# Turning the expert stage's matrices on TensorE instead of VectorE

## The chip, the cores and the metric

The program runs on one core of one Trainium2 chip. The metric is the device time of one execution in microseconds (us); 1 ns is a thousandth of that. The core's engines work in parallel, each through its own list of instructions, and meet only at semaphores: TensorE (PE in the profile; its weight loads are listed as PEld), VectorE (DVE), ScalarE (ACT), GpSimd (POOL), and SyncE (SP), which here only starts transfers from memory.

## What is computed

The program is a decoder of two layers over 256 tokens of 1024 numbers in float32. The change lies in its last part, the mixture of experts of the second layer. Of eight experts each token takes its two best ones. An expert multiplies a token's 1024 numbers by two matrices of 1024 x 3584, combines the results, and multiplies by a third of 3584 x 1024:

```python
def swiglu(x, w_gate, w_up, w_down):
    return (jax.nn.silu(x @ w_gate) * (x @ w_up)) @ w_down

def run_block(args):            # one expert, with the tokens that chose it
    tok, e = args
    xb = x_pad[tok]
    return swiglu(xb, w_gate[e], w_up[e], w_down[e])

y = jnp.zeros((T + 1, D), f32).at[slot_tok].add(
    yb.reshape(n_slots, D).astype(f32) * slot_gate[:, None])   # gate weight, then back to the tokens' rows
```

## The kernel before

The expert stage runs over items. An item is one expert with up to 96 of its tokens (`CAP`), and this input has 8 of them. Items 0 to 6 are written out (the first as `peeled`), and on ScalarE and VectorE the rest runs in a loop.

Weights come in blocks of 2 MB, each in one of seven slots of on-chip memory, so that up to six are ahead of the one in use. An item has 21 blocks. The 3584 hidden columns are cut into four chunks c = 0 to 3; the first three have two halves, the last (`LAST`) one. The order of an item's blocks is gate 0, up 0 (two blocks each), gate 1, up 1, down 0, gate 2, up 2, down 1 (two each), gate 3, up 3 (one each), down 2 (two), down 3 (one). TensorE works them off in this order (`run_item`), and SyncE refills a slot when the block in it is used (`block_used`).

A block is 8 calls of `by_tokens` (line 2365). The tokens are the stationary operand, 32 at a time, and the weights stream past them. The array is split into four column groups of 32: three hold one third of the 96 tokens each, over 384 weight columns (line 2368), and the fourth takes the remaining 128 columns for each third in turn (line 2370). A float32 matmul leaves two records in the trace.

After up c, VectorE multiplies silu(gate) by up into `H` (line 1648, semaphore `H_done`), with tokens on the partitions (hidden columns of the fourth group are on the last 32). The down blocks need H turned, hidden columns on the partitions. `turn_hidden` (line 1624) does this on VectorE in 16 instructions for each chunk, every one of which turns 32 x 32 squares (line 1629), and signals `HT_done`, for which TensorE waits ahead of down c.

A matrix of zeros and ones, `mine`, says which token is in which of an item's 96 places. `turn_mine` (line 1616) turns it in 12 such instructions, and ScalarE copies the result into `mineT` (line 967). Ahead of an item, `gather` (line 2337) multiplies tokens by such a matrix to collect them, for two items at once after items 0, 2 and 4 and for one after items 6 and 7; it stands behind up 3. After an item, its output Y is split into `Yhi` and `Ylo` on VectorE (lines 1612 and 1614), `scatter` (line 2352) multiplies both by `mineT` into banks 6 and 7, and VectorE adds the result to `htok`, each token weighted with its gate `gnow` (line 1594). The two scatters of an item stand inside the next item, behind gate 0 and the first block of up 0.

## Time and profile before

| | |
|---|---|
| median of 3 runs | 1592.28 us (1591.04 to 1592.41) |
| the profiled execution | 1591.04 us, of which the span of instructions is 1589.1 us |
| TensorE busy | 1491.6 us, 94% of the span |
| VectorE busy | 648.5 us, 41% |
| ScalarE busy | 277.2 us, 17% |
| expert stage | from about 652 us to the end |
| the turns on VectorE in it | line 1629: 142.0 us and 34.5 us; line 1621: 22.7 us |

How to read it: busy times of the engines overlap, so they don't add up to the span. The chain of waits goes back from the last instruction to whatever released each step, and its shares do add up: TensorE has 87% of it, 36% at line 2370 and 19% at line 2368, the two lines of `by_tokens`. A record of a matmul is longer than the distance to the next one, since matmuls are pipelined; the cadence is read from the starts. PEclk is the clock granted to TensorE: 1.0 is 2.4 GHz and 0.5 is 1.2 GHz.

### The profile page before, as it was taken

Reading aid. Unit: us, or ns where it says so; the run is one execution under the profiler, and the core shown is the slowest. Engines: PE = TensorE matmul, PEld = TensorE weight load, DVE = VectorE, ACT = ScalarE, POOL = GpSimd, SP = SyncE. Lnnn points to the kernel's source line nnn. Section 1 sums busy time; section 2 is a strip of 40 time slices with the busy share of each in tenths; the row PEclk is TensorE's granted clock in tenths of the full one; section 3 lists DMA queues with packets and bytes.
Section 4 is the critical chain, followed back from the end, with each engine's and each line's share of the span. In section 5 each row is a group of like instructions: output and inputs, shape, how many; then the busy total and the mean of one; then the engine's idle time right before and its main releaser. Section 6 shows DMA issues by size and latency. Waiting matters only on the chain.

```text
span 1589.1 us, 46789 instructions
## 1 busy us (share of the span) xinstructions
PE 1491.6 (94%) x21833; PEld 1418.5 (89%) x21833; DVE 648.5 (41%) x1486; ACT 277.2 (17%) x472; POOL 19.0 (1%) x21
## 2 busy tenths in 40 slices
PE   7898999997946889899999999999999999999997
PEld 6667999997934778899999999999999999999996
DVE  6933554447477641342142222322333223323323
ACT  3324443434234201200100000000001000001001
POOL 0000000000000210000000000000000000000000
PEclk9999999999966999799999999999999999999998
DMA  9131554463400008399999999999999999999980
GB/s 317 40 131 54 212 212 169 151 223 116 159 1 0 3 15 319 113 390 401 366 370 405 392 385 383 371 394 405 379 394 383 363 399 406 376 401 382 363 333 29
DMA packets 135653, 425.24 MB, mean 268 GB/s; under 512 B 9786, under 2 KB 12964, under 8 KB 135332
## 3 DMA queue, kind: packets, MB, share of 16 engines
q1 hardware_dynamic: 133536, 420.59, 69.6%
q8 instruction: 173, 2.83, 0.7%
q10 hardware_dynamic: 1924, 1.64, 0.4%
q14 instruction: 20, 0.16, 0.0%
HBM read 421.18 MB, written 1.05 MB: 266 GB/s over the span
## 4 chain that ended last, share of the span: by engine, by line
PE 87%; DVE 10%; ACT 2%; issue 1%; DMA 0%; SPq 0%; DVEq 0%; ACTq 0%
PE bank L2370 36%; PE bank L2368 19%; PE bank L1992 5%; PE bank L1994 5%; PE bank L1993 5%; PE bank L1967 2%; PE bank L1736 1%; PE bank L2347 1%; PE bank L1980 1%; PE bank L1902 1%; PE bank L1985 1%; DVE xnT L1008 1%; PE bank L2356 1%; PE bank L2200 1%; PE bank L2185 1%
## 5 line engine op out<-in xcount | busy, mean ns | idle before, releaser
L2370 PE MATMUL bank<-ring,yT 128*32 128x128 f32 x5760 | 635.5, 273 | 0.0
L2368 PE MATMUL bank<-ring,yT 128*32 128x384 f32 x5760 | 631.3, 489 | 1.1 <-ACT yT L934 1.1
L2370 PEld LDWEIGHTS bank<-ring,yT 128*32 128x32 f32 x5760 | 627.6, 110 | 0.0
L2370 PE MATMUL bank<-ring,arena 128*32 128x128 f32 x2304 | 255.6, 273 | 0.0
L2368 PE MATMUL bank<-ring,arena 128*32 128x384 f32 x2304 | 255.1, 490 | 0.0
L2370 PEld LDWEIGHTS bank<-ring,arena 128*32 128x32 f32 x2304 | 251.1, 110 | 0.0
L1994 PE MATMUL bank<-arena_r,ring_r 128*128 128x256 f32 x688 | 193.8, 282 | 0.0
L1629 DVE STREAM_TRANSPOSE arena<-arena 32x192 f32<-32x192 f32 x384 | 142.0, 370 | 124.5 <-PE bank L2370 119.4
L2368 PEld LDWEIGHTS bank<-ring,yT 128*32 128x32 f32 x5760 | 182.0, 108 | 6.4 <-issue 5.1
L1648 DVE TENSOR_TENSOR arena<-arena,bank 128x384 f32<-128x384 f32 x56 | 28.9, 551 | 310.4 <-PE bank L2370 285.9
L1992 PE MATMUL bank<-arena_r,ring_r 128*128 128x256 f32 x528 | 147.9, 280 | 1.3 <-DVE arena_r L1249 1.3
L1993 PE MATMUL bank<-arena_r,ring_r 128*128 128x256 f32 x528 | 147.2, 279 | 0.0
L961 ACT ACTIVATE arena<-bank 128x384 f32<-128x384 f32 x56 | 24.9, 489 | 694.7 <-PE bank L2370 694.7
L1236 DVE TENSOR_TENSOR ring_r<-ring,ring_r 128x2048 fp32r<-128x2048 f32 (+1 forms) x46 | 98.7, 2152 | 89.5 <-ACT ring_r L729 89.4
L1994 PEld LDWEIGHTS bank<-arena_r,ring_r 128*128 128x128 f32 x688 | 130.8, 190 | 0.0
L1992 PEld LDWEIGHTS bank<-arena_r,ring_r 128*128 128x128 f32 x528 | 99.2, 188 | 1.7 <-issue 1.4
L729 ACT ACTIVATE ring_r<-ring 128x2048 fp32r<-128x2048 f32 (+1 forms) x46 | 82.7, 1802 | 95.0 <-PE bank L1994 89.3
L1993 PEld LDWEIGHTS bank<-arena_r,ring_r 128*128 128x128 f32 x528 | 99.1, 188 | 0.1
L2368 PEld LDWEIGHTS bank<-ring,arena 128*32 128x32 f32 x2304 | 65.0, 108 | 0.4
L1594 DVE SCALAR_TENSOR_TENSOR arena<-bank,arena 128x512 f32<-128x512 f32 x32 | 22.5, 746 | 97.2 <-PE bank L2357 97.2
L1992 PE MATMUL bank<-yT_r,ring_r 128*128 128x256 f32 x160 | 46.8, 293 | 8.9 <-DVE arena_r L1242 5.5
L1736 PE MATMUL bank<-xnT,ring 128*128 128x256 f32 x192 | 45.6, 398 | 8.0 <-DVE arena L1206 5.7
(450 smaller groups left out, 1364.7 us busy)
## 6 DMA issues: line engine op xcount, KB each, us to landing
ring<-in_moe_w_gate SPq DMA_DIRECT2D x56, 2048.0 KB, 10.6
ring<-in_moe_w_up SPq DMA_DIRECT2D x56, 2048.0 KB, 10.7
ring<-in_moe_w_down SPq DMA_DIRECT2D x56, 2048.0 KB, 10.7
ring<-in_ffn_w_gate SPq DMA_DIRECT2D x5, 2048.0 KB, 8.1
ring<-in_ffn_w_up SPq DMA_DIRECT2D x5, 2048.0 KB, 7.8
ring<-in_ffn_w_down SPq DMA_DIRECT2D x5, 2048.0 KB, 7.8
ring<-in_o_w_in SPq DMA_DIRECT2D x5, 2048.0 KB, 7.9
ring<-in_e_w_in SPq DMA_DIRECT2D x4, 2048.0 KB, 16.6
```

The costliest lines, as they stand in the source:

```text
L729: act_.activation(pair(h, src.shape[1])[0], src, ACT.Copy).then_inc(sem("hi_done"), 1)
L961: last = act_.activation(MO["silu"][:, FM * i:FM * i + FM], bank[i][:, 0:FM], ACT.Silu)
L1236: v.tensor_tensor(lo, src, hi.bitcast(f32), SUB).then_inc(sem("lo_done"), 1)
L1629: last = v.transpose(to[QUAD[b], :, 32 * a:32 * a + 32], Hc[QUAD[a], 0:to.shape[1], 32 * b:32 * b + 32])
L1648: last = v.tensor_tensor(MO["H"][:, s_], MO["silu"][:, s_], bank[2 + i][:, 0:FM], MUL)
L1736: last = pe_.matmul(dst(i)[0:width, :], w[:, k, i * P:i * P + width], xnT[:, k, :], start=(k == 0), stop=(k == KD - 1))
L1967: last = pe_.matmul(half(bank[2 + i // 2], i), view(n + i // 4)[:, k, (i % 4) * P:(i % 4) * P + P], yT[:, k, :], start=(k == 0), stop=(k = ...
L1992: pe_.matmul(dst, w[0], x[0], start=start, stop=False, skip_group_check=True)
L1993: pe_.matmul(dst, w[1], x[0], start=False, stop=False, skip_group_check=True)
L1994: return pe_.matmul(dst, w[0], x[1], start=False, stop=stop, skip_group_check=True)
L2368: pe_.matmul(b[QUAD[m], 0:FM], x(m), w[:, 0:FM], start=start, stop=stop, skip_group_check=True)
L2370: last = pe_.matmul(b[QUAD[3], P * m:P * m + P], x(m), w[:, FM:FB], start=start and m == 0, stop=stop, skip_group_check=True)
```

## The change

Both turns move to TensorE. `turn_hidden` becomes 6 transposes of 128 x 128 (3 for the last chunk) against the identity matrix into banks 6 and 7, and a new function `ht_copy` on ScalarE copies them to `ht`. TensorE issues the turn of chunk c - 1 behind the first block of gate c, and that of chunk 3 behind up 3 and the gather. `turn_mine` becomes two transposes of 128 x 96 into bank 7, and two matmuls of one column, which put each place's gate weight beside it; ScalarE copies both. With the gate weight known for each place (`gslot`), VectorE applies it when Y is split, and the addition to `htok` is a plain one. The gather waits once, for `H_done`, ahead of its first matmul, instead of for `moe_silu` and `H_done` ahead of its last four and its last two columns of tiles.

```diff
--- before.py
+++ after.py
@@ -356,7 +356,7 @@
 
     MOE_LAYOUT = [("xtok", NT * D), ("htok", NT * D), ("xhi", NT * D), ("ht", 2 * FM), ("onehot", 2 * NT * CAP),
                                ("mine", NT * CAP), ("mineT", T), ("silu", 2 * FM), ("H", 2 * FM),
-                               ("Y", D), ("Yhi", D), ("Ylo", D), ("gnow", 2), ("gfin", D), ("router", KD * NE),
+                               ("Y", D), ("Yhi", D), ("Ylo", D), ("gnow", 2), ("gslot", 1), ("gfin", D), ("router", KD * NE),
                                ("lg", NT * NE), ("e1", NT * NE), ("e2", NT * NE), ("t16", NT * NE),
                                ("sel", NT * NE), ("gate", NT * NE), ("rank", NT * NE), ("m12", 16),
                                ("cnt", 4 * NE), ("oh", ITEMS * NE), ("ohx", ITEMS * NE),
@@ -375,9 +375,6 @@
     xg = yT_flat[:, 0:2 * KD * CAP].rearrange("p (k s) -> p k s", k=KD)
     ht = [x.rearrange("p (j s) -> p j s", j=3) for x in (
         MO["ht"][:, 0:FM], MO["ht"][:, FM:2 * FM], yT_flat[:, 2 * KD * CAP:2 * KD * CAP + FM])]
-    mineT0 = arena[:, MOFF["oh"]:MOFF["oh"] + T]
-    htc = MO["ht"].rearrange("p (j s) -> p j s", s=P)
-    Hc = MO["H"].rearrange("p (j s) -> p j s", s=P)
     GATHER_BANKS = [1, 3, 0, 2]
     PAIRED = NE - 2
 
@@ -944,6 +941,13 @@
                 last = act_.activation(MO["Y"][QUAD[m], FB + FM:D], bank[5][QUAD[3], P * m:P * m + P], ACT.Copy)
             last.then_inc(sem("Y_copied"), 1)
 
+        def ht_copy(it, c):
+
+            act.wait_ge(sem("HT_done"), NWC * it + c + 1)
+            for i in range(halves(c)):
+                last = act_.activation(flat(ht[i if c < LAST else 2]), bank[6 + i][:, 0:FM], ACT.Copy)
+            last.then_inc(sem("ht_copied"), 1)
+
         act.wait_ge(sem("work_ready"), 1)
         act.wait_ge(sem("gather_done"), 1)
         gather_copy()
@@ -954,6 +958,8 @@
                 y_main(it)
             for j, (kind, c, x) in enumerate(expert_blocks):
                 if kind == "gate" and x == halves(c) - 1:
+                    if c:
+                        ht_copy(it, c - 1)
                     act.wait_ge(sem("block_used"), NEB * it + j + 1)
                     if c or not peeled:
                         act.wait_ge(sem("H_done"), NWC * it + c)
@@ -964,7 +970,9 @@
                 act.wait_ge(sem("gather_done"), gathers_by(it + 1))
                 gather_copy(next_items(it))
             act.wait_ge(sem("mineT_done"), it + 1)
-            act_.activation(mineT[0:CAP, :], mineT0[0:CAP, :], ACT.Copy).then_inc(sem("mineT_copied"), 1)
+            act_.activation(mineT[0:CAP, :], bank[7][0:CAP, 0:T], ACT.Copy)
+            act_.activation(MO["gslot"][0:CAP, :], bank[7][0:CAP, T:T + 1], ACT.Copy).then_inc(sem("mineT_copied"), 1)
+            ht_copy(it, LAST)
 
         act.sem_inc(sem("Y_copied"), 1)
         run_item(0, peeled=True)
@@ -1590,8 +1598,8 @@
 
         def add_scattered(t, b, done):
             for i in range(2):
-                x = htok[:, t, 512 * i:512 * i + 512]
-                last = v.scalar_tensor_tensor(x, bank[b + i][:, :], MO["gnow"][:, t:t + 1], x, MUL, ADD)
+                last = v.tensor_tensor(htok[:, t, 512 * i:512 * i + 512], htok[:, t, 512 * i:512 * i + 512],
+                                       bank[b + i][:, :], ADD)
             last.then_inc(done, 1)
 
         onehots(0, 1)
@@ -1606,29 +1614,14 @@
                 last = v.tensor_copy(MO["Y"][QUAD[m], FM:FB], bank[4][QUAD[3], P * m:P * m + P])
             last.then_inc(sem("Y_side"), 1)
             dve.wait_ge(sem("Y_side"), n)
+            dve.wait_ge(sem("mineT_copied"), n)
+            g = MO["gslot"][0:CAP, :]
             for i in range(2):
                 y, hi, lo = (x[0:CAP, FB * i:FB * i + FB] for x in (MO["Y"], Yhi, Ylo))
                 dve.wait_ge(sem("Y_copied"), 2 * n + i)
-                v.tensor_scalar(hi, y, 1.0, None, MUL).then_inc(sem("Yhi_ready"), 1)
+                v.tensor_scalar(hi, y, g, None, MUL).then_inc(sem("Yhi_ready"), 1)
                 dve.wait_ge(sem("Yhi_ready"), 2 * n + i)
-                v.tensor_tensor(lo, y, hi.bitcast(f32), SUB).then_inc(sem("Ylo_ready"), 1)
-
-        def turn_mine():
-
-            for a in range(4):
-                for b in range(CAP // 32):
-                    to = mineT0[QUAD[b], :].rearrange("s (t p) -> s t p", t=NT)[:, :, 32 * a:32 * a + 32]
-                    last = v.transpose(to, mine[QUAD[a], :, 32 * b:32 * b + 32])
-            last.then_inc(sem("mineT_done"), 1)
-
-        def turn_hidden(c):
-
-            for a in range(4):
-                for b in range(4):
-                    to = htc if c < LAST else ht[2]
-                    last = v.transpose(to[QUAD[b], :, 32 * a:32 * a + 32],
-                                       Hc[QUAD[a], 0:to.shape[1], 32 * b:32 * b + 32])
-            last.then_inc(sem("HT_done"), 1)
+                v.scalar_tensor_tensor(lo, y, g, hi.bitcast(f32), MUL, SUB).then_inc(sem("Ylo_ready"), 1)
 
         def run_item(it, peeled=False):
             if not peeled:
@@ -1651,18 +1644,11 @@
                     if next_items(it):
                         onehots(it + 1, next_items(it))
                     for t in range(NT):
-                        v.tensor_copy(MO["gnow"][:, t:t + 1], gatep[:, t, bass.ds(it, 1)])
+                        v.tensor_scalar(mine[:, t, :], C("time")[:, 0:CAP], slotp[:, t, bass.ds(it, 1)], None,
+                                        ALU.is_equal)
                     for t in range(NT):
-                        last = v.tensor_scalar(mine[:, t, :], C("time")[:, 0:CAP], slotp[:, t, bass.ds(it, 1)], None,
-                                               ALU.is_equal)
+                        last = v.tensor_copy(MO["gnow"][:, t:t + 1], gatep[:, t, bass.ds(it, 1)])
                     last.then_inc(sem("mine_ready"), 1)
-                    dve.wait_ge(sem("mine_ready"), it + 1)
-                    turn_mine()
-                if kind == "up" and x == halves(c) - 1:
-                    if 0 < c < LAST:
-                        dve.wait_ge(sem("block_used"), NEB * it + expert_blocks.index(("down", c - 1, 1)) + 1)
-                    dve.wait_ge(sem("H_done"), NWC * it + c + 1)
-                    turn_hidden(c)
 
         run_item(0, peeled=True)
         for it in range(1, NE - 1):
@@ -2334,14 +2320,10 @@
                                       stop=(t == 1))
             last.then_inc(sem("gather_done"), 1)
 
-        def gather(n, filled):
+        def gather(n):
 
             w = n * CAP
             for k in range(KD):
-                if k == KD - 4:
-                    pe.wait_ge(sem("moe_silu"), filled)
-                if k == KD - 2:
-                    pe.wait_ge(sem("H_done"), filled)
                 for t in range(NT):
                     for i, part in enumerate((mhi, mlo)):
                         last = pe_.matmul(bank[GATHER_BANKS[k // 2]][:, (k % 2) * w:(k % 2) * w + w],
@@ -2380,6 +2362,28 @@
 
             o = place_of(it) + 32 * m
             return xg[:, k, o:o + 32]
+
+        def turn_hidden(it, c):
+
+            pe.wait_ge(sem("H_done"), NWC * it + c + 1)
+            if c:
+                pe.wait_ge(sem("ht_copied"), NWC * it + c)
+            else:
+                pe.wait_ge(sem("scattered"), NT * it + NT)
+            for i in range(halves(c)):
+                for j in range(3):
+                    o = FM * i + j * P
+                    last = pe_.transpose(bank[6 + i][:, j * P:j * P + P], MO["H"][:, o:o + P], ident)
+            last.then_inc(sem("HT_done"), 1)
+
+        def turn_mine():
+
+            for t in range(NT):
+                pe_.transpose(bank[7][0:CAP, t * P:t * P + P], mine[:, t, :], ident)
+            for t in range(NT):
+                last = pe_.matmul(bank[7][0:CAP, T:T + 1], mine[:, t, :], MO["gnow"][:, t:t + 1], start=(t == 0),
+                                  stop=(t == NT - 1))
+            last.then_inc(sem("mineT_done"), 1)
 
         def run_item(it, peeled=False):
             for j, (kind, c, x) in enumerate(expert_blocks):
@@ -2395,7 +2399,7 @@
                 if kind == "up" and x == 0 and (c or not peeled):
                     pe.wait_ge(sem("H_done"), NWC * it + c)
                 if kind == "down" and x == 0:
-                    pe.wait_ge(sem("HT_done"), NWC * it + c + 1)
+                    pe.wait_ge(sem("ht_copied"), NWC * it + c + 1)
                 pe.wait_ge(loaded, count)
                 for k in range(nk):
                     for i in range(n // FB):
@@ -2411,16 +2415,22 @@
                 if kind == "gate" and c == 0 and x == 1 and not peeled:
                     pe.wait_ge(sem("Yhi_ready"), 2 * it + 1)
                     pe.wait_ge(sem("Ylo_ready"), NT * it)
-                    pe.wait_ge(sem("mineT_copied"), it)
-                    pe.wait_ge(sem("scattered"), NT * it)
                     scatter(0)
                 if kind == "up" and c == 0 and x == 0 and not peeled:
                     pe.wait_ge(sem("scattered"), NT * it + 1)
                     scatter(1)
-                if kind == "up" and c == LAST and next_items(it):
-                    pe.wait_ge(sem("onehot_ready"), gathers_by(it + 1))
-                    pe.wait_ge(sem("mlo_ready"), 1)
-                    gather(next_items(it), NWC * it + c + 1)
+                if kind == "gate" and c and x == 0:
+                    turn_hidden(it, c - 1)
+                if kind == "up" and c == LAST:
+                    if next_items(it):
+                        pe.wait_ge(sem("onehot_ready"), gathers_by(it + 1))
+                        pe.wait_ge(sem("mlo_ready"), 1)
+                        pe.wait_ge(sem("H_done"), NWC * it + c + 1)
+                        gather(next_items(it))
+                    pe.wait_ge(sem("mine_ready"), it + 1)
+                    pe.wait_ge(sem("ht_copied"), NWC * it + c)
+                    turn_mine()
+                    turn_hidden(it, c)
 
         pe.sem_inc(sem("scatter_done"), NT)
         run_item(0, peeled=True)
@@ -2432,7 +2442,6 @@
                 run_item(it)
         pe.wait_ge(sem("Yhi_ready"), 2 * n_items + 1)
         pe.wait_ge(sem("Ylo_ready"), NT * n_items)
-        pe.wait_ge(sem("mineT_copied"), n_items)
         for t in range(NT):
             scatter(t, 6 - 6 * t)
 
```

TensorE in item 0, from the last call of the first block of gate 1 on, before. `ring` holds the weights, `yT` the tokens; each row is a matmul with the partitions and columns that it writes.

```order
L2368 MATMUL bank<-ring,yT 32x384 x3
L2370 MATMUL bank<-ring,yT 32x128 x3
L2368 MATMUL bank<-ring,yT 32x384 [waits slot3_loaded]
L2368 MATMUL bank<-ring,yT 32x384 x2
L2370 MATMUL bank<-ring,yT 32x128 x3
```

The same place with the change; `con` is the identity and `arena` holds H.

```order
L2350 MATMUL bank<-ring,yT 32x384 x3
L2352 MATMUL bank<-ring,yT 32x128 x3
L2376 MATMUL bank<-con,arena 128x128 [waits scattered,H_done]
L2376 MATMUL bank<-con,arena 128x128 x5
L2350 MATMUL bank<-ring,yT 32x384 [waits slot3_loaded]
L2350 MATMUL bank<-ring,yT 32x384 x2
```

Six transposes over the full width of the array now stand between two blocks of 32-wide matmuls; the same happens behind gate 2 and gate 3.

TensorE in item 0 behind up 3, before: the gather (`arena_r`) and the first of down 2.

```order
L2347 MATMUL bank<-arena_r 128x192 [waits mlo_ready,onehot_ready]
L2347 MATMUL bank<-arena_r 128x192 x15
L2347 MATMUL bank<-arena_r 128x192 [waits moe_silu]
L2347 MATMUL bank<-arena_r 128x192 x7
L2347 MATMUL bank<-arena_r 128x192 [waits H_done]
L2347 MATMUL bank<-arena_r 128x192 x7
L2368 MATMUL bank<-ring,arena 32x384 [waits slot6_loaded,HT_done]
```

With the change:

```order
L2329 MATMUL bank<-arena_r 128x192 [waits H_done,mlo_ready,onehot_ready]
L2329 MATMUL bank<-arena_r 128x192 x31
L2382 MATMUL bank<-con,arena 96x128 [waits ht_copied,mine_ready]
L2382 MATMUL bank<-con,arena 96x128
L2384 MATMUL bank<-arena 96x1 x2
L2376 MATMUL bank<-con,arena 128x128 [waits ht_copied,H_done]
L2376 MATMUL bank<-con,arena 128x128 x2
L2350 MATMUL bank<-ring,arena 32x384 [waits slot6_loaded,ht_copied]
```

The wait for H moves ahead of all 32 matmuls of the gather, and seven instructions follow them.

ScalarE in item 0 and the start of item 1, before (line 961 is silu, 934 the gathered tokens, 967 mineT, 941 the output Y):

```order
L961 ACTIVATE arena<-bank 128x384 x7
L934 ACTIVATE yT<-bank 128x384 x4
L967 ACTIVATE arena_r<-arena 96x256
L941 ACTIVATE arena<-bank 96x384
L942 ACTIVATE arena<-bank 96x384
```

With the change (line 967 is silu, 948 the new copy of the turned H, 931 the gathered tokens, 973 and 974 mineT and the gate weights, 938 Y):

```order
L967 ACTIVATE arena<-bank 128x384 x2
L948 ACTIVATE arena<-bank 128x384 x2
L967 ACTIVATE arena<-bank 128x384
L931 ACTIVATE yT<-bank 128x384 x4
L973 ACTIVATE arena_r<-bank 96x256
L974 ACTIVATE arena<-bank 96x1
L948 ACTIVATE yT<-bank 128x384
L938 ACTIVATE arena<-bank 96x384
```

The copy of a chunk's turned H goes ahead of the silu of the next chunk, and the last one behind the gathered tokens and mineT.

## Rows read from the trace of the kernel before

**Rows 1.** The page: span, granted clock and DMA share in 40 slices.
```profile
span 1589.1 us, 46789 instructions
PEclk9999999999966999799999999999999999999998
DMA  9131554463400008399999999999999999999980
```

**Rows 2.** Waits, 640 to 1560 us: waiter, releaser, total us, times, longest.
```profile
DVE arena L1648 <- PE bank L2370: 285.9, 26, 17.2
PEld bank L2368 <- issue: 5.1, 14, 0.4
PE bank L2368 <- ACT yT L934: 1.1, 1, 1.1
```

**Rows 3.** Waits of the queue that starts the transfers, whole span.
```profile
SPq L497 <- PE bank L2370: 820.5, 161, 41.5
```

**Rows 4.** The page, DMA issues: count, KB each, median us from issue to landing.
```profile
ring<-in_moe_w_down SPq DMA_DIRECT2D x56, 2048.0 KB, 10.7
```

**Rows 5.** Windows: length; busy (records) of PE, PEld, DVE, ACT, POOL; clock, DMA, GB/s.
```profile
794.72:805.06 10.34, 10.34 (x199) 10.34 (x191) 6.87 (x18) 0.00 (x0) 0.00 (x0) 1.00 0.93 345
826.16:836.64 10.48, 10.48 (x201) 10.48 (x198) 5.79 (x16) 0.13 (x1) 0.00 (x0) 1.00 1.04 395
...
794.72:907.28 112.56, 112.56 (x2033) 111.26 (x2028) 34.75 (x98) 5.09 (x13) 0.00 (x0) 1.00 1.01 391
907.28:1023.73 116.45, 116.45 (x2065) 114.85 (x2059) 35.62 (x103) 6.72 (x17) 0.00 (x0) 1.00 1.00 381
```

**Rows 6.** Timeline of TensorE: transposes of 128 x 128, each its own row.
```profile
49.10 0.27 PE L1796 MATMUL bank<-con,arena 128*128 128x128 f32 x1
...
49.76 0.27 PE L1796 MATMUL bank<-con,arena 128*128 128x128 f32 x1
```

**Rows 7.** Timeline: eight transposes in one row, in another stage.
```profile
643.12 1.95 PE L2308 MATMUL bank<-con,hT 128*128 128x128 f32 x8
```

**Rows 8.** Windows at those transposes and ahead of the second ones.
```profile
48.50:52.00 3.50, 2.67 (x28) 1.93 (x22) 3.47 (x5) 2.69 (x5) 0.00 (x0) 1.00 0.00 0
...
631.70:635.30 3.60, 3.59 (x32) 3.60 (x33) 0.00 (x0) 0.00 (x0) 0.00 (x0) 0.98 0.00 0
...
643.10:645.20 2.10, 1.97 (x9) 1.57 (x9) 1.58 (x9) 0.69 (x2) 0.00 (x0) 0.50 0.00 0
```

**Rows 9.** The chain of waits around a scatter and a gather: start, us.
```profile
893.57 0.55 PE bank L2370 x5
894.11 0.43 PE bank L2356
894.54 0.23 PE bank L2357
...
895.24 0.25 PE bank L2368
...
980.47 3.75 PE bank L2347 x32
```

**Rows 10.** Timeline of SyncE around the end of an item: starts of transfers.
```profile
894.14 7.02 SPq L497 DMA_DIRECT2D ring<-in_moe_w_down  x2
907.28 5.61 SPq L497 DMA_DIRECT2D ring<-in_moe_w_gate  x2
```

**Rows 11.** Timeline of VectorE: the product H of chunk 3 beside a gather.
```profile
980.57 0.55 DVE L1648 TENSOR_TENSOR arena<-arena,bank 128x384 f32<-128x384 f32 x1 [4.42 <-PE bank L2370]
```

**Rows 12.** Groups by line and shape, from 600 us on: busy us, mean ns.
```profile
L1594 DVE SCALAR_TENSOR_TENSOR arena<-bank,arena 128x512 f32<-128x512 f32 x32 | 22.5, 746 | 97.2 <-PE bank L2357 97.2
...
L1612 DVE TENSOR_SCALAR arena_r<-arena 96x512 fp32r<-96x512 f32 x16 | 6.7, 420 | 0.5
...
L1656 DVE TENSOR_SCALAR arena<-con,arena 128x96 f32<-128x96 f32 x16 | 3.5, 260 | 0.0
...
L1227 DVE TENSOR_TENSOR hT<-hT,bank 128x512 f32<-128x512 f32 x4 | 2.8, 688 | 27.3 <-PE bank L1967 27.3
```

## The prediction, made before the changed kernel was run

> **What bounds the kernel now.** The slices of the page come first [rows 1]: from the eighteenth slice on the DMA engines are as busy as they can be and TensorE has its full clock, so the expert stage could be bound by either. The waits decide it [rows 2]. Over 920 us of this stage TensorE's matmuls wait once for ScalarE, 1.1 us, at its very start, and its weight loads have 5.1 us of "issue" in 14 pieces, two for each later item, which are its two scatters. No wait for a weight transfer is listed. VectorE waits 285.9 us for TensorE at one line alone. The queue that starts the transfers waits for TensorE 820.5 us in 161 waits [rows 3]: a slot is refilled when TensorE has used it. A transfer lands 10.7 us after its issue [rows 4], and the block that it brings is needed six blocks later. A block lasts 10.48 / 2 = 5.24 us [rows 5], so 31 us, and some 20 us of cover are left. TensorE sets the pace, and whatever is put into its list there is paid in full.
>
> How long an item takes: 112.56 us without a gather, 116.45 us with one [rows 5]. The difference of 3.89 us is what the gather's 32 matmuls cost; the chain has them at 3.75 us [rows 9].
>
> **What goes.** VectorE's turns, some 20 us in an item. They lie in its idle time: TensorE never waits for them [rows 2], so their removal is worth nothing. Nothing is late in their place either.
>
> **The turn of H on TensorE.** 21 transposes an item: 6 behind the first block of gates 1, 2 and 3, and 3 behind up 3. The trace has the same operation, 128 x 128 of float32 against the identity, one record each. At full clock the starts at 49.10 and 49.76 lie six apart, 0.11 us each [rows 6], with the clock at 1.00 [rows 8]. Another row has eight in 1.95 us, 0.24 each [rows 7], but at a clock of 0.50 [rows 8]. In the expert stage the clock is 1.00 [rows 5], so I take 0.11; 0.24 is kept for a rival. Six cost 0.66 us.
>
> Each group also interrupts the 32-wide matmuls. What an interruption costs is read at the scatter, which does the same. On the chain its first matmul takes 0.43 us where a later one takes 0.23, and the first step after it takes 0.25 where a pass of the fourth column group takes 0.55 / 5 = 0.11 [rows 9]. So 0.20 + 0.14 = 0.34 us over its own work. The starts of transfers say the same from outside: the two blocks with a scatter in them take 6.65 us (894.14 to 894.14 + 7.02 - 0.37 = 900.79, 0.37 being one issue) and 6.49 us (to 907.28) [rows 10], which is 1.41 and 1.25 us over 5.24, against 4 x 0.23 = 0.92 of matmul. That is 0.33 to 0.49 of interruption. The gather has less: 3.89 - 3.75 = 0.14 beside what its own 3.75 holds. I take 0.35, with ends at 0.15 and 0.6. A group of six is then 1.0 us, 24 groups 24.2 us.
>
> The Trainium skill ("TensorEngine Tiling (Array Packing)", Tiling Modes, Key Properties) says that changing the tiling mode drains TensorE, and under its Restrictions that float32 transposes can't run in column tiling, so that every turn must pay it. The 0.34 us agrees. If nothing were drained, the 27 added interruptions (24, and 3 behind up 3 where no gather stands) would be free and the sum 9.5 us smaller.
>
> The waits in front of these groups cost nothing. H is done one block before its turn (its product takes 0.55 us [rows 11] for each half, the block 5.24), and so is the copy of the turn before. Behind a turn, ScalarE has the rest of gate c and all of up c before down c - 1 needs its copy. At gate 3 the copy of two halves stands ahead of the silu, about 1 us each; up 3 covers both with 5.24 us.
>
> **Behind up 3.** Two transposes for `mine`, 0.22. Two float32 matmuls of one column, two records each. The nearest row is a stretch of nothing but matmuls of 8 columns, 32 in 3.59 us [rows 8], 0.112 each, so 0.45 for four. Three transposes of H, 0.33. Together 1.0 us. Five items have a gather, so no further interruption. But now the whole gather waits for H. It began at 980.47 [rows 9]; the product of H started at 980.57 and takes 0.55 [rows 11], so TensorE stands still until 981.12 and a semaphore later: 0.65 to 0.85 us, taken as 0.75. Before, the wait stood ahead of the last two tiles, 24 x 0.117 = 2.8 us into the gather, and was met. Five times 1.75 is 8.75 us. The three items without a gather (1, 3, 5) pay 1.0 + 0.35, and their first 0.67 us (`mine`) cover the wait for H: 4.05 us. The last copy on ScalarE, behind the gathered tokens and mineT, has 10.5 us of down 2 as cover.
>
> **The end of the program.** After the last item nothing lies beside the split of Y. The two multiplications by 1.0 (512 columns, 420 ns) become multiplications by a column of numbers; one with such a column takes 260 ns for 96 columns [rows 12]. From these two I can't say whether it is slower for 512: 0 to 0.3 us each. Against it, the additions to `htok` go from 746 ns to that of a plain one, 688 ns [rows 12], three on the path. Net -0.2 to +0.45, taken as +0.1. In the items all this has 10 us of cover.
>
> **Sum.** 24.2 + 8.75 + 4.05 + 0.1 = 37.1 us. Against the profiled execution, 1591.04 us, that is 1628.1. It lies 1.24 us under the median of the runs, so I forecast 1629 us, 2.3% more. With 0.15 per interruption and 0.65 per wait the sum is 31.1, with 0.6 and 0.85 it is 44.6.
>
> **Rivals.**
> The clock falls. In the stage ahead of the experts it was 0.98 during matmuls of 8 columns, and 0.50 in the stretch with eight transposes a few us later [rows 8]. If the turns pulled it down, 184 transposes at 0.24 instead of 0.11 add 24 us and 32 records of the one-column matmuls at twice 0.112 another 3.6: 1657 us, and more if the blocks behind them are caught too. Against it: the transposes around 49 us ran at 1.00 [rows 8], and here each group is 0.7 us between blocks of 5 us at 1.00 [rows 5]. 5%.
> A page's rule would have it so. The Trainium skill ("TensorE: Matmul & The Clock Gate", Part 4: PE-mode transpose) says that the full clock doesn't engage for transposes, as they don't count as busy time in the same way. One of the two stretches agrees, the other doesn't.
>
> The transfers set the pace after all, and the added work lies in their shadow: 1592 us. For it: a DMA share of 1.00 to 1.04 at 390 GB/s [rows 5]. Against it: no wait of TensorE for them, and items with a gather are longer by the gather's full 3.89 us, which a transfer-bound stage would have swallowed. 3%.
>
> VectorE's turns slow TensorE's reads, and their removal pays. They keep VectorE busy 142.0 + 34.5 + 22.7 = 199 us. To be worth 37 us, TensorE would have to be 19% slower beside them than elsewhere; from there on the change is a gain, and at 25% it would be 1629 - 50 = 1579 us. Against it: two blocks with 6.87 us of VectorE beside them took 10.34 us, two with 5.79 us took 10.48 [rows 5]. 3%.
>
> **How the numbers follow.** The forecast has 89%. Its own sum reaches from 31 to 45 us, so 1623 to 1637. Its terms come from other instructions (a transpose after a 32-wide matmul is nowhere in the stage), so I let the range reach to 1618 below and to 1645 above, where a partly slower clock would put it; the rivals stay outside. A measurement of this kernel tells about 0.2%, 3 us, from no change. Faster 0.03, same 0.03, slower 0.94.
>
> **What would show it.** In the changed profile: 21 transposes an item at line 2376, 0.11 us apart, at a granted clock of 1.00; items without a gather near 112.6 + 3 x 1.0 + 1.35 = 117.0 us and with one near 116.45 + 3 x 1.0 + 1.75 = 121.2 us; TensorE waiting 0.75 us for the product H ahead of each gather, five times; VectorE in the stage down to a third of its busy time; TensorE still with no wait for transfers. The forecast is wrong if transposes lie 0.2 us or more apart, if an interruption costs far from 0.35 us, if TensorE waits at `ht_copied`, or if blocks without any turn in them change their 5.24 us.

## The result and the profile after

The changed kernel takes 1632.68 us (median of 4, 1629.67 to 1633.81) against 1591.66 us for the kernel before beside it: a ratio of 1.025, 95% interval 1.0238 to 1.0264. The profiled execution takes 1628.5 us with a span of 1626.6 us, 37.5 us more span than before [rows 1].

The page of the changed kernel, with the busy times of the engines and the same slices as in [rows 1]:

```profile
span 1626.6 us, 46697 instructions
...
PE 1524.2 (94%) x22049; PEld 1440.0 (89%) x22049; DVE 449.4 (28%) x878; ACT 301.3 (19%) x536; POOL 19.0 (1%) x21
...
PEclk9999999999957898999999999999999999999998
DMA  9131655363200044699999998999999999998980
```

VectorE lost 199 us of busy time (648.5 to 449.4), and the program still grew by 37.5 us: nothing had been waiting for its turns. The slices of the expert stage show nothing else, since one of them is 41 us long.

Waits of the changed kernel from 640 to 1600 us (waiter, releaser, total us, times, longest):

```profile
ACT arena L948 <- PE bank L2376: 560.9, 24, 26.1
...
PEld bank L2350 <- issue: 10.7, 46, 0.4
...
PEld bank L2376 <- issue: 4.8, 24, 0.2
...
PE bank L2329 <- DVE arena L1641: 3.9, 5, 0.8
```

TensorE still waits for no transfer. New are five waits of 0.8 us for the product H ahead of a gather, and an "issue" gap at each of the 24 groups of transposes. It never waits for ScalarE's copy (line 948); ScalarE waits for it.

The chain of waits of the changed kernel, around the turn of chunk 2 and the end of up 3 in item 1 (start, us, what):

```profile
868.45 0.55 PE bank L2352 x5
868.99 0.81 PE bank L2376 x6
869.80 0.25 PE bank L2350
...
875.27 0.57 DVE arena L1641
875.88 0.55 PE bank L2376 x3
876.43 0.25 PE bank L2350
```

Six transposes take 0.81 us and the first step after them 0.25 where a pass takes 0.11: 0.95 us for a group, the same shape as the scatter had [rows 9]. In an item without a gather the product H is on the chain for a moment (875.27): `mine` covers its wait nearly, and not quite.

Item lengths are read best from the copy of Y on ScalarE, which starts when an item ends. In the kernel before these starts lie 112.57 us apart where the item has no gather and 116.40 to 116.45 where it has one, as in [rows 5]. The changed kernel, its timeline of ScalarE:

```profile
1013.30 0.49 ACT L938 ACTIVATE arena<-bank 96x384 f32<-96x384 f32 x1 [14.38 <-PE bank L2352]
...
1130.07 0.49 ACT L938 ACTIVATE arena<-bank 96x384 f32<-96x384 f32 x1 [15.37 <-PE bank L2352]
...
1251.05 0.49 ACT L938 ACTIVATE arena<-bank 96x384 f32<-96x384 f32 x1 [14.38 <-PE bank L2352]
...
1367.83 0.49 ACT L938 ACTIVATE arena<-bank 96x384 f32<-96x384 f32 x1 [15.37 <-PE bank L2352]
...
1492.02 0.49 ACT L938 ACTIVATE arena<-bank 96x384 f32<-96x384 f32 x1 [17.28 <-PE bank L2352]
...
1612.92 0.49 ACT L938 ACTIVATE arena<-bank 96x384 f32<-96x384 f32 x1 [15.04 <-PE bank L2352]
```

Item 3 takes 116.77 us (forecast 117.0), item 4 120.98 (forecast 121.2), item 7 120.90. Item 6 has the same work as item 7 and takes 124.19. What is different there is the clock. Windows of the changed kernel behind the gathers of item 2 and item 6 (columns as in [rows 5]):

```profile
993.00:999.00 6.00, 6.00 (x74) 5.83 (x77) 0.00 (x0) 2.34 (x7) 0.00 (x0) 1.00 1.00 388
...
1468.30:1472.30 4.00, 4.00 (x32) 4.00 (x32) 0.00 (x0) 0.00 (x0) 0.00 (x0) 0.88 1.03 406
1472.30:1474.10 1.80, 1.80 (x11) 1.50 (x10) 0.00 (x0) 1.37 (x6) 0.00 (x0) 0.50 1.02 410
1474.10:1477.00 2.90, 2.90 (x30) 2.47 (x33) 0.00 (x0) 0.49 (x1) 0.00 (x0) 0.50 0.45 178
...
1480.00:1482.00 2.00, 2.00 (x45) 2.00 (x41) 0.00 (x0) 0.00 (x0) 0.00 (x0) 1.00 0.00 0
```

From 1471.3 to 1478.1 us TensorE has 1.2 GHz instead of 2.4 and works at half its speed, which costs 3.25 us, about half of those 6.8 us. Ahead of it stand a stop of 0.8 us and the gather for one item, whose matmuls have 96 columns where those of items 0, 2 and 4 have 192.

The 37.5 us of the profiled execution therefore are: items 1, 3 and 5, 3 x 4.2 = 12.6; items 0, 2, 4 and 7, 4 x 4.53 = 18.1; item 6, 4.53 + 3.25 = 7.8; and 0.9 off the end and 0.1 off the start.

### The profile page after: what moved, and what is told of

Same layout as the page of the kernel before. It is cut to its first block, busy times and chain, and to the rows that moved or that the text cites. A ratio compares the mean times of both kernels' runs of the same rounds, so it can differ in the third digit from the quotient of the medians.

```text
span 1626.6 us, 46697 instructions
## 1 busy us (share of the span) xinstructions
PE 1524.2 (94%) x22049; PEld 1440.0 (89%) x22049; DVE 449.4 (28%) x878; ACT 301.3 (19%) x536; POOL 19.0 (1%) x21
## 3 DMA queue, kind: packets, MB, share of 16 engines
q8 instruction: 175, 2.87, 0.7%
## 4 chain that ended last, share of the span: by engine, by line
PE 86%; DVE 10%; ACT 2%; issue 1%; DMA 0%; DVEq 0%; SPq 0%; ACTq 0%
PE bank L2352 35%; PE bank L2350 20%; PE bank L1978 5%; PE bank L1980 5%; PE bank L1979 5%; PE bank L1953 2%; PE bank L2376 1%; PE bank L1722 1%; PE bank L2329 1%; PE bank L1966 1%; PE bank L1888 1%; PE bank L1971 1%; DVE xnT L1016 1%; PE bank L2338 1%; PE bank L2186 1%
## 5 line engine op out<-in xcount | busy, mean ns | idle before, releaser
L2352 PEld LDWEIGHTS bank<-ring,yT 128*32 128x32 f32 x5760 | 625.7, 110 | 0.0
L2352 PEld LDWEIGHTS bank<-ring,arena 128*32 128x32 f32 x2304 | 252.2, 111 | 0.4
L2350 PEld LDWEIGHTS bank<-ring,yT 128*32 128x32 f32 x5760 | 215.3, 109 | 10.5 <-issue 9.1
L948 ACT ACTIVATE arena<-bank 128x384 f32<-128x384 f32 x48 | 20.9, 488 | 560.9 <-PE bank L2376 560.9
L2350 PEld LDWEIGHTS bank<-ring,arena 128*32 128x32 f32 x2304 | 85.2, 109 | 1.6 <-issue 1.5
L967 ACT ACTIVATE arena<-bank 128x384 f32<-128x384 f32 x56 | 24.9, 489 | 141.2 <-PE bank L2352 141.2
L1722 PEld LDWEIGHTS bank<-xnT,ring 128*128 128x128 f32 x192 | 37.9, 199 | 14.6 <-DVE arena L1214 5.8
```

Source lines behind the costliest of these rows:

```text
L948: last = act_.activation(flat(ht[i if c < LAST else 2]), bank[6 + i][:, 0:FM], ACT.Copy)
L967: last = act_.activation(MO["silu"][:, FM * i:FM * i + FM], bank[i][:, 0:FM], ACT.Silu)
L1722: last = pe_.matmul(dst(i)[0:width, :], w[:, k, i * P:i * P + width], xnT[:, k, :], start=(k == 0), stop=(k == KD - 1))
L2350: pe_.matmul(b[QUAD[m], 0:FM], x(m), w[:, 0:FM], start=start, stop=stop, skip_group_check=True)
L2352: last = pe_.matmul(b[QUAD[3], P * m:P * m + P], x(m), w[:, FM:FB], start=start and m == 0, stop=stop, skip_group_check=True)
```

## The experiments

The two theories: TensorE pays for its own new work and its waits (P), or the transposes pull the clock down (C). A third, that the change has a hidden gain on TensorE from VectorE's silence, stood as a rival too.

**The changed kernel again.** No edit.

> The changed kernel once more, to see how its executions spread. In its profile the granted clock of TensorE fell to 0.50 for some 5 us behind one of the five gathers (item 6), which cost 3.2 us; the executions measured without that profile took 1629.67 to 1633.81 us. Theory (the clock falls at gathers by chance of timing): executions lie at 1628 to 1635 us in steps of about 3 us, one step for each fall, and the profile shows zero to three stretches at 0.50 inside the expert stage, each behind a gather. Rival (the difference to the forecast is a steady cost somewhere else): executions within 1 us of each other, and no second stretch at 0.50.

Measured: 1631.48 us (1629.07 to 1633.64), ratio 1.0245 (1.0232 to 1.0258). The profile has item 3 at 116.78, item 4 at 120.98 and item 6 at 124.20 us, again with the clock at 0.50 behind its gather and nowhere else in the stage. So the fall in item 6 is no accident of one execution. The executions do spread, but not in steps of 3 us, as I had expected. Of 22 executions of the changed kernel the four with a mean clock of 0.964 took 1628.36 to 1628.71 us, those with 0.963 1629.46 to 1630.26, and the ten with 0.961 1632.11 to 1634.03. The spread follows the mean clock. Most of it can lie ahead of the experts, where no kernel here was edited: over all 13 profiles the first block of the stage begins between 656.5 and 660.8 us. Windows up to that block, first the changed kernel's, then the next experiment's (columns as in [rows 5]):

```profile
0.00:656.84 656.84, 569.88 (x5482) 508.91 (x5482) 362.03 (x681) 222.25 (x339) 19.00 (x21) 0.92 0.36 128
...
0.00:659.94 659.94, 576.22 (x5482) 513.43 (x5482) 362.03 (x681) 222.18 (x339) 19.00 (x21) 0.91 0.36 128
```

The same work takes 3.1 us longer, with TensorE's clock at 0.91 instead of 0.92. The kernel before spreads as much (1590.4 to 1596.9 in the runs beside the last experiments).

**The gather's waits back in their place.**

```diff
-        def gather(n):
+        def gather(n, filled):
             for k in range(KD):
+                if k == KD - 4:
+                    pe.wait_ge(sem("moe_silu"), filled)
+                if k == KD - 2:
+                    pe.wait_ge(sem("H_done"), filled)
...
-                        pe.wait_ge(sem("H_done"), NWC * it + c + 1)
-                        gather(next_items(it))
+                        gather(next_items(it), NWC * it + c + 1)
```

> The changed kernel, with the gather's waits where they were before: for silu ahead of its last four column tiles and for H ahead of its last two. Theory (the stall of 0.75 us in front of the gather is paid five times, and it is what lets the clock fall): 3.8 us less for the stalls and another 3 to 4 us for the falls, so 1625 to 1626 us, with no stretch at 0.50 in the expert stage. Rival (the transposes and one-column matmuls behind the gather let the clock fall, as they count for less): 3.8 us less only, 1629 us, and stretches at 0.50 stay. Second rival (TensorE's stall was covered by something that is late anyway): no change, 1632.7 us.

Measured: 1625.32 us (1622.91 to 1625.47), ratio 1.0197 (1.0184 to 1.021), 6.2 us under the changed kernel beside it. The timeline of ScalarE in this kernel:

```profile
1368.43 0.49 ACT L938 ACTIVATE arena<-bank 96x384 f32<-96x384 f32 x1 [15.37 <-PE bank L2356]
...
1488.55 0.49 ACT L938 ACTIVATE arena<-bank 96x384 f32<-96x384 f32 x1 [15.04 <-PE bank L2356]
...
1608.70 0.49 ACT L938 ACTIVATE arena<-bank 96x384 f32<-96x384 f32 x1 [15.04 <-PE bank L2356]
```

Items 6 and 7 now take 120.12 and 120.15 us: the stop was worth 0.8 us an item, and the fall is gone with it, although every transpose is still there. A sixth of what the change costs was the place of one wait. This speaks against C, though from two narrow gathers of one profile.

**`mine` turned ahead of the gather.**

```diff
                 if kind == "up" and c == LAST:
+                    pe.wait_ge(sem("mine_ready"), it + 1)
+                    pe.wait_ge(sem("ht_copied"), NWC * it + c)
+                    turn_mine()
                     if next_items(it):
...
-                    turn_mine()
                     turn_hidden(it, c)
```

> The changed kernel, with the turn of mine and its gate weights (0.67 us of TensorE) issued ahead of the gather, inside the time in which TensorE waits for H. Theory: about 0.6 us of each of the five stalls is filled, 3 us less, and TensorE's longest stop in front of a gather is 0.2 us, so that falls of the clock become rare: 1626 to 1629 us. Rival (one-column matmuls and transposes are what lets the clock fall, wherever they stand): 3 us less only, 1629.7 us, with stretches at 0.50 as before.

Measured: 1630.12 us (1624.98 to 1630.48), ratio 1.0223 (1.0207 to 1.024). Items with a gather take 120.44 us, 0.54 less: the 0.6 us filled, as expected. But item 7 takes 121.99 us, 1.55 more, with the clock down behind its gather (windows, columns as in [rows 5]):

```profile
1590.00:1592.00 2.00, 2.00 (x19) 1.54 (x22) 0.00 (x0) 1.47 (x7) 0.00 (x0) 0.60 0.00 0
1592.00:1594.00 2.00, 2.00 (x24) 1.77 (x20) 0.00 (x0) 0.23 (x1) 0.00 (x0) 0.55 0.00 0
```

So a stop of 0.2 us, with small matmuls ahead of it, does not rule the fall out, and the expectation that falls become rare is not borne out. The median also lies above the 1626 to 1629 us expected. Two of the five executions took 1625 us, three 1630. The profiled one is of the faster two although it holds the fall, and its stage begins earliest of all profiles, at 656.5 us: the 5 us between the two sorts are not this fall.

**The stop alone, in the kernel before.**

```diff
             w = n * CAP
+            pe.wait_ge(sem("H_done"), filled)
             for k in range(KD):
-                if k == KD - 4:
-                    pe.wait_ge(sem("moe_silu"), filled)
-                if k == KD - 2:
-                    pe.wait_ge(sem("H_done"), filled)
```

> The kernel before, with one edit: the gather waits for H ahead of its first matmul. Nothing is turned on TensorE. Theory (stall alone): five times 0.75 us, 3.8 us more than before, 1595.5 us, and if the stall with a gather behind it is enough to let the clock fall, up to 7 us more, with a stretch at 0.50 behind a gather. Rival (the falls need the transposes): 1595.5 us in all executions, clock 1.00 throughout the expert stage. Second rival (the stall was hidden): 1591.7 us.

Measured: 1600.95 us (1599.18 to 1603.47), ratio 1.005 (1.0038 to 1.0062), 7.4 us more than before. Timeline of TensorE, the gather of item 6:

```profile
1442.66 5.10 PE L2344 MATMUL bank<-arena_r 128*128 128x96 f32 x32 [0.80 <-DVE arena L1648]
```

Windows of the same kernel there (columns as in [rows 5]):

```profile
1445.00:1449.00 4.00, 4.00 (x29) 3.74 (x33) 1.97 (x8) 1.20 (x5) 0.00 (x0) 0.50 1.02 401
1449.00:1453.00 4.00, 4.00 (x56) 3.66 (x52) 0.00 (x0) 0.08 (x1) 0.00 (x0) 0.67 0.43 172
```

The same gather in the kernel before:

```profile
1438.43 3.78 PE L2347 MATMUL bank<-arena_r 128*128 128x96 f32 x32
```

No transpose is anywhere near, and the clock falls to 0.50 in the middle of the gather, which takes 5.10 us instead of 3.78. Item 6 takes 120.52 us, item 7 117.19, items 2 and 4 117.33 and 117.32: 0.88 us for the stop, 3.2 for the fall.

**The stop filled with work for nothing.** The changed kernel, with two matmuls of the identity while TensorE waits for H.

```diff
+                        pe.wait_ge(sem("ht_copied"), NWC * it + c)
+                        keep_warm(bank[7], 2)
                         pe.wait_ge(sem("H_done"), NWC * it + c + 1)
                         gather(next_items(it))
```

> The changed kernel, with two matmuls of the identity (256 columns, 0.43 us each at full clock, results unused) in the time in which TensorE waits for H ahead of each gather. Theory (the stop of TensorE in front of a narrow gather is what lets the clock fall): no stretch at 0.50 in the expert stage, items with a gather 121.0 to 121.2 us and item 6 the same instead of 124.2, 3 us less than the changed kernel. Rival (the narrow matmuls behind the stop are enough): item 6 stays at 124.2 us or item 7 takes its place.

Measured: 1629.58 us (1626.44 to 1629.96), ratio 1.0216 (1.0202 to 1.023). Item 6 takes 121.01 us, item 7 120.98, items 2 and 4 121.00; the clock is 1.00 from 660 us to the end of the last item. The gather of item 6 in it:

```profile
1471.36 3.86 PE L2329 MATMUL bank<-arena_r 128*128 128x96 f32 x32
```

The place of the stop costs the same 0.8 us as ever, since the filling does no work that counts, but this profile has no fall. By this profile an execution without a fall takes 1626.2 to 1630.5 us if its stage begins at 656.5 to 660.8 us, and all five (1626.4 to 1630.0) lie in that.

Over all profiles: where TensorE stops for 0.8 us ahead of the gather (the changed kernel twice, and the kernels with the stop alone, split groups and doubled turns), four of ten gathers of 96 columns have a fall behind or in them, and none of fifteen of 192 columns. With `mine` first the stop is 0.2 us, and one of two narrow gathers has a fall, none of three wide ones. Where it does not stop (before, waits in their place, filled stop, dummies, `mine` only, and both with scatters together), none of fourteen narrow ones has. These are not independent cases: the changed kernel, profiled twice, fell both times at item 6 and not at item 7. So the stop is a condition of the fall as far as these profiles go; why it strikes one narrow gather and not the next stays open.

**More interruptions, the same transposes.**

```diff
-                if kind == "gate" and c and x == 0:
-                    turn_hidden(it, c - 1)
+                if kind == "gate" and c:
+                    turn_hidden(it, c - 1, None if c == LAST else x)   # half x of the chunk alone
```

> The changed kernel, with the turns of chunks 0 and 1 cut in two: three transposes behind the first block of the next gate and three behind its second. The same number of transposes, 16 more interruptions of the 32-wide matmuls. Theory (an interruption costs 0.3 to 0.35 us beside its transposes): 16 x 0.3 = 4.8 us more than the changed kernel, which is +46 us on the kernel before. Rival (the transposes themselves are what costs, 0.95 / 6 = 0.16 us each, and switching is free): no change.

Measured: 1636.82 us (1635.33 to 1638.21), ratio 1.0271 (1.0257 to 1.0285), 44.1 us over the kernel before beside it, where 46 were expected. Items 3 and 4 take 117.37 and 121.56 us, so two more interruptions cost 0.59 us: 0.30 us each, 4.7 us in all. Item 6 again has a fall, 124.75 us. The 4.7 us by items agree with the 4.8 expected; the medians are too coarse for this, as the changed kernel lies 37.9 and 41.0 us over before in its two sets.

**More transposes, the same interruptions.**

```diff
-                    last = pe_.transpose(bank[6 + i][:, j * P:j * P + P], MO["H"][:, o:o + P], ident)
+                    for _ in range(2):
+                        last = pe_.transpose(bank[6 + i][:, j * P:j * P + P], MO["H"][:, o:o + P], ident)
```

> The changed kernel, with every transpose of H issued twice in a row into the same place. The same interruptions, 168 more transposes. Theory (0.11 us each at full clock): 18.5 us more than the changed kernel, +59 us on the kernel before. Rival (a group costs 0.95 us whatever is in it, its interruption being most of it): under 5 us more. Rival (longer groups let the clock fall): over 25 us more, with stretches at 0.50.

Measured: 1648.52 us (1645.54 to 1653.29), ratio 1.0351 (1.0332 to 1.037), 55.9 us over before, where 59 were expected. The chain of waits:

```profile
842.02 1.46 PE bank L2377 x12
843.48 0.25 PE bank L2350
```

Six more transposes add 1.46 - 0.81 = 0.65 us, 0.11 each. Items 3 and 4 take 119.09 and 123.28 us, 2.3 more for 21 transposes. Groups of 12 don't move the clock either; this profile has no fall in the stage, and one fall is about what the total lacks to 59.

**Transposes in the kernel before, VectorE's turns kept.**

```diff
+                if kind == "gate" and c and x == 0:
+                    pe.wait_ge(sem("scattered"), NT * it + NT)
+                    for i in range(2):
+                        for j in range(3):
+                            pe_.transpose(bank[6 + i][:, j * P:j * P + P], ident, ident)
```

> The kernel before, with VectorE's turns kept, and six transposes of the identity matrix into banks 6 and 7 behind the first block of gates 1, 2 and 3; their results are not used. Theory (TensorE pays for what is put in its list, and VectorE's turns cost it nothing): 24 x 0.95 = 22.8 us more than before, 1614.5 us, and items without a gather at 112.56 + 2.85 = 115.4 us. Rival (VectorE's turns slow TensorE, so that the changed kernel already has a gain in its sum): the groups cost more than 0.95 us here, and the time is above 1616 us. Rival on the clock (transposes let it fall): stretches at 0.50 behind the groups, each some 3 us.

Measured: 1617.24 us (1613.96 to 1617.7), ratio 1.0147 (1.0133 to 1.0161), 24.6 us over before. Timeline of ScalarE:

```profile
1010.69 0.49 ACT L941 ACTIVATE arena<-bank 96x384 f32<-96x384 f32 x1 [13.93 <-PE bank L2370]
...
1126.08 0.49 ACT L941 ACTIVATE arena<-bank 96x384 f32<-96x384 f32 x1 [21.11 <-PE bank L2370]
...
1245.38 0.49 ACT L941 ACTIVATE arena<-bank 96x384 f32<-96x384 f32 x1 [13.93 <-PE bank L2370]
```

Items 3 and 4 take 115.39 and 119.30 us, 2.82 and 2.85 more than before: 0.95 us for a group with VectorE's turns beside it, the same as without them in the changed kernel. The median alone (over 1616 us) would have spoken for the rival; the items don't, and they are the finer measure. Single blocks say the same: by the starts of the fourth group's matmuls, a block with nothing added takes 5.24 us in this kernel, in the kernel before and in the changed one. VectorE's silence is worth nothing to TensorE. The clock is 1.00 in all items here, so the rival on the clock fails too.

**`mine` alone on TensorE.** The kernel before with `turn_mine`, the gate weights and the new split of Y as in the change; H stays on VectorE.

```diff
                     gather(next_items(it), NWC * it + c + 1)
+                if kind == "up" and c == LAST:
+                    pe.wait_ge(sem("mine_ready"), it + 1)
+                    pe.wait_ge(sem("scattered"), NT * it + NT)
+                    turn_mine()
```

> The kernel before, with one part of the change alone: mine is turned on TensorE behind up 3 with the gate weights beside it, the gate weight is applied when Y is split; H is still turned on VectorE and the gather waits as before. Theory: 0.67 us in each of eight items and three interruptions of 0.35 us where no gather stands, and 0.1 us at the end: 6.5 us more than before, 1598.2 us. Rival (the small matmuls behind the gather let the clock fall without any stall): over 9 us more, with a stretch at 0.50 behind a gather.

Measured: 1598.59 us (1597.98 to 1599.54), ratio 1.0035 (1.0021 to 1.0049), 5.9 us more, where 6.5 were expected. Items 3 and 4 take 113.31 and 116.93 us, 0.74 and 0.48 more than before, where I had 1.02 and 0.67. Two transposes of 0.11 leave 0.26 for the four records of one column, 0.065 each: the row that I took them from was of 8 columns over the full 128 partitions, at 0.112. The clock keeps 1.00.

**A version that beats both.** If an interruption costs about 0.3 us, the two scatters of an item belong together. The kernel before, with the second scatter in banks 4 and 5:

```diff
                     scatter(0)
+                    scatter(1, 4)
-                if kind == "up" and c == 0 and x == 0 and not peeled:
-                    pe.wait_ge(sem("scattered"), NT * it + 1)
-                    scatter(1)
...
                     pe.wait_ge(sem("HT_done"), NWC * it + c + 1)
+                    if c == 0 and not peeled:
+                        pe.wait_ge(sem("scattered"), NT * it + NT)
...
-                    add_scattered(t, 6, sem("scattered"))
+                    add_scattered(t, 6 - 2 * t, sem("scattered"))
```

> The kernel before, with both scatters of an item behind gate 0, the second into banks 4 and 5, which Y has left by then; down 0 waits for both additions. Nothing else is moved. Theory (an interruption of the 32-wide matmuls costs 0.3 us by itself): seven interruptions fewer, 0.3 us in each item from 1 on, 112.25 us without a gather, 2.1 us in all, 1590.6 us by the median of before. Rival (what costs is the first matmul of a new bank, not the interruption): no change.

Measured: 1590.96 us (median of 10, 1589.41 to 1592.14) against 1594.54 for before in the same runs, ratio 0.9978 (0.9969 to 0.9988). Timeline of ScalarE:

```profile
1002.67 0.49 ACT L941 ACTIVATE arena<-bank 96x384 f32<-96x384 f32 x1 [13.94 <-PE bank L2370]
...
1114.89 0.49 ACT L941 ACTIVATE arena<-bank 96x384 f32<-96x384 f32 x1 [20.17 <-PE bank L2370]
```

112.22 us for item 3 instead of 112.57, 0.35 us for one interruption taken away, and in items 1 to 7 2.4 us. That also answers the rival of the expectation, since the second scatter still opens new banks. The other 1.1 us of this profile are off the end (13.5 us against 14.6), where the clock happened to fall later, as it did in the changed kernel. This kernel is the fastest here.

**And a warm end.** The same, with seven matmuls of the identity ahead of the last two scatters.

```diff
+        keep_warm(bank[7], 7)
         pe.wait_ge(sem("Yhi_ready"), 2 * n_items + 1)
```

> As the kernel with both scatters together, and seven matmuls of the identity (256 columns, results unused) in TensorE's idle time while the last Y is split, so that its clock does not fall ahead of the last two scatters. Theory: the last eight matmuls lie 0.23 us apart instead of 0.43, 1.4 us off the end, and with the 2.1 us 3.5 us in all, 0.2% under the kernel before. Rival (the additions on VectorE set the end, not the scatters): 0.3 us at the end only.

Measured: 1592.7 us (median of 12, 1589.63 to 1596.0), ratio to before 0.9994 (0.9984 to 1.0004): the gain is lost again. The timeline of TensorE at the end:

```profile
1577.39 3.29 PE L1708 MATMUL bank<-con 128*128 128x256 f32 x14 [2.87 <-issue]
...
1580.33 0.58 PE L2356 MATMUL bank<-arena_r 96*128 96x512 f32 x1
1580.75 0.40 PE L2357 MATMUL bank<-arena_r 96*128 96x512 f32 x1
1580.98 0.40 PE L2356 MATMUL bank<-arena_r 96*128 96x512 f32 x1
```

The clock did what was wanted, since the scatters lie 0.23 us apart. But TensorE reached these matmuls only 2.87 us after its last block (in its list the read of the number of items and the branch on it stand between), and seven of them took it past the moment when Y was split. From the end of the last item to the end of the program it is 16.1 us, against 14.6 in the kernel before.

## Why the prediction came out as it did

The direction, the cause and the size of most terms held, and the median lies 3.7 us over the forecast, inside the range. That the sum of 37.1 us comes within 0.4 of the profiled 37.5 is luck: a fall of the clock of 3.25 us was not in it, and its other terms are 2.85 us too large together. Step by step, for the profiled execution:

- **TensorE sets the pace; what VectorE loses is worth nothing.** Shown. With VectorE's turns beside them or without, a group costs 0.95 us, and a block with nothing added 5.24 us.
- **24 groups, 24.2 us.** Three groups add 2.84 us to an item, and 8 x 2.84 = 22.7. The transposes are 0.11 us each (doubled turns); an interruption is 0.30 (split groups) to 0.35 (scatters together), and 0.26 for `mine` alone, where I had 0.35.
- **Behind up 3, with a gather, 1.75 us each.** 4.53 - 2.84 = 1.7. Inside it two errors cancel: the one-column matmuls were sized too high (0.45 us against 0.26), and the wait for H too low (0.75 against 0.83 by putting it back, 0.88 by adding it to the kernel before).
- **Behind up 3, without a gather, 1.35 us each.** 4.21 - 2.84 = 1.37, but again by two errors that cancel. `mine` with its interruption costs 0.74 us, not 1.02, and three transposes 0.33. The 0.3 us left are a wait for H, which I had put at nothing: `mine` takes 0.48 us, not 0.67, and does not cover it.
- **The end, +0.1 us.** It came out 0.9 us shorter, by luck. The end is 13.7 us against 14.6, as six of the last eight matmuls found the clock still at full speed: 0.23 us apart instead of 0.43. In the profiles of the new split of Y without that luck the end is 14.7 to 14.8 us, so the split itself costs some 0.1 us, as sized.
- **The clock is 1.00 in the expert stage.** This step failed. The stop ahead of the gather was priced as lost time alone, 0.75 us. In the gather of item 6 it also let the clock fall, at 3.25 us. The sum agreed only in total: 35.3 us from the items, 3.25 from the fall, 0.9 and 0.1 back at end and start.
- **The rival on the clock** had the right event and the wrong cause. It blamed the transposes. With the same transposes and no stop the profile has no fall; with the stop and no transposes it has one. The Trainium skill ("TensorE: Matmul & The Clock Gate", Part 4: PE-mode transpose) says that the full clock doesn't engage for transposes. The runs here differ from it: 288 transposes in groups of 12, and 144 in groups of 6, between blocks at full clock, ran at 1.00.
- **The interruption.** Each change from 32-wide matmuls to full-width instructions and back cost 0.26 to 0.35 us. The Trainium skill ("TensorEngine Tiling (Array Packing)", Tiling Modes, Key Properties) says that changing the tiling mode drains TensorE. The runs agree with that as far as a price goes; whether it is a drain that takes the time, none of them tells.
- **The bounds of the sum.** By its own terms they come to 31.2 and 44.4 us, not 31.1 and 44.6; nothing hangs on it.

The other 3.5 us between the profiled difference (37.5) and that of the first medians (41.0) are not steady: in the second set the medians lie 37.9 us apart, and over all executions on record 38.5 (1632.1 us, 27 of the changed kernel, against 1593.6, 46 of the one before). Both profiled executions began the stage early, at 656.8 and 656.9 us. Other profiles began it up to 3.9 us later with a lower clock ahead of it, which is enough to fill the gap; that it did so in just these executions is not shown, as they have no profile.

## What to carry to other kernels

Where one engine's list is full and another's has gaps, don't move work onto the full one to simplify the other, however few microseconds each piece takes: count the pieces, and add for each the price of interrupting what runs there (0.3 us here), which is as large as three transposes. Keep waits as late in a list as the data allow; one wait moved ahead of 32 matmuls cost 6 us of the 38. And if such interruptions can't be avoided, put them next to each other: that alone took 0.35 us off each item with a scatter in the kernel before.

## What was not expected of the hardware

- TensorE had been at 2.4 GHz for hundreds of microseconds, stopped for 0.8 us, ran 32 matmuls of 96 columns, and during or behind them fell to 1.2 GHz for 6.8 us, in four of ten cases. Behind a stop of 0.2 us it fell once in two cases, for 3.4 us. With matmuls of 192 columns behind the stop it did not, in eighteen cases.
- With the stop filled by two matmuls whose results nobody uses the clock stayed up in the two narrow gathers profiled, although the item took as long.
- In the one place where TensorE's list has a read of one number from memory and a branch on it, 2.87 us passed on TensorE between its last block and the next matmul; that these two take the time is read from the list, not tested.
